# A two-block transformer kernel on one core: fixed expert lanes with weights loaded ahead in the first expert stage, and weights as the stationary operand of gate and up in the 128-row items of the second

**Trace summary.** How to read it: one execution, slowest core, us unless ns; L and a number is a source line. 1 busy time by engine, 2 the same in 40 slices (tenths; PEclk the granted TensorE clock), 3 DMA queues, 4 the chain that set the end, 5 groups by cost and what they waited for, 6 DMA issues and landing times.

```text
span 1320.7 us, 12118 instructions
## 1 busy us (share of the span) xinstructions
PE 1053.4 (80%) x4247; PEld 496.9 (38%) x4247; DVE 376.0 (28%) x863; ACT 220.0 (17%) x473; POOL 85.3 (6%) x144
## 2 busy tenths in 40 slices
PE   6999998955666665699999997899889988755554
PEld 3545542522121211145556544544444444311111
DVE  1793113241000000134703126322122221234113
ACT  2204112210000100122623121111111111100000
POOL 3000002001000000000000000101011010121000
PEclk9999997967888888899999997899999998977887
DMA  8442468239999999943788865788988898899993
GB/s 279 191 191 95 161 217 314 105 144 421 422 421 421 421 421 422 415 122 104 307 325 317 302 228 222 285 295 323 330 326 340 317 333 303 343 417 419 421 422 156
DMA packets 71432, 396.78 MB, mean 300 GB/s; under 512 B 16956, under 2 KB 19272, under 8 KB 39464
## 3 DMA queue, kind: packets, MB, share of 16 engines
q1 hardware_dynamic: 56200, 330.11, 64.2%
q0 software_dynamic: 11888, 54.19, 11.1%
q10 hardware_dynamic: 3312, 12.06, 2.2%
HBM read 347.05 MB, written 50.24 MB: 301 GB/s over the span
## 4 chain that ended last, share of the span: by engine, by line
PE 53%; DMA 37%; DVE 4%; SPq 3%; issue 2%; ACT 2%; ACTq 0%; DVEq 0%; POOLq 0%; POOL 0%
DMA wring<-in_w_pack 33%; PE bank L726 26%; PE bank L926 7%; PE bank L912 3%; PE bank L884 3%; PE bank L737 3%; PE bank L867 2%; PE bank L770 2%; DMA wring<-in_w_ada 2%; PE bank L753 1%; SPq L468 1%; PE bank L967 1%; PE bank L903 1%; DMA wring<-in_pack_z.0 1%; DMA PR<-xn_dram,token_now 1%
## 5 line engine op out<-in xcount | busy, mean ns | idle before, releaser
L726 PE MATMUL bank<-wring,hT 128*128 128x512 f32 (+3 forms) x608 | 251.7, 575 | 8.4 <-DVEq L1503 3.8
L867 PE MATMUL bank<-wring,kT 128*32 128x512 f32 x832 | 126.6, 765 | 96.3 <-DMA wring<-in_w_pack 92.0
L926 PE MATMUL bank<-wring,qT 128*128 128x512 f32 x352 | 160.8, 611 | 27.0 <-DMA wring<-in_w_pack 24.1
L726 PEld LDWEIGHTS bank<-wring,hT 128*128 128x128 f32 x608 | 114.5, 201 | 136.4 <-issue 127.6
L926 PEld LDWEIGHTS bank<-wring,qT 128*128 128x128 f32 x352 | 67.0, 196 | 107.1 <-issue 102.2
L867 PEld LDWEIGHTS bank<-wring,kT 128*32 128x32 f32 x832 | 29.5, 136 | 190.3 <-DMA wring<-in_w_pack 111.3
L912 PE MATMUL bank<-wring,PT 128*128 128x512 f32 x184 | 82.9, 593 | 1.9 <-ACT PT L1306 1.9
L884 PE MATMUL bank<-wring,kiT 128*32 128x512 f32 x416 | 58.9, 717 | 20.2 <-DMA wring<-in_w_pack 18.8
L726 PE MATMUL bank<-wring,yT 128*128 128x512 f32 x160 | 69.5, 593 | 1.6 <-issue 0.9
L1938 DVE TENSOR_TENSOR PT<-bank,PT 128x256 f32<-128x256 f32 x22 | 9.3, 424 | 214.6 <-ACT PT L1303 214.6
L1928 DVE TENSOR_SCALAR qT<-bank,gs,modc 128x128 f32<-128x128 f32 x184 | 60.8, 402 | 3.7 <-PE bank L903 3.0
(11 more groups left out here) (357 smaller groups left out, 1008.9 us busy)
## 6 DMA issues: line engine op xcount, KB each, us to landing
wring<-in_w_pack SPq DMA_DIRECT2D x178, 1024.0 KB, 20.4
wring<-in_w_pack SPq DMA_DIRECT2D x22, 2048.0 KB, 12.4
y_dram<-gateB SPq DMA_DIRECT2D x8, 4096.0 KB, 19.3
wring<-in_w_ada POOLq DMA_DIRECT2D x24, 1024.0 KB, 7.2
y_dram<-PR ACTq DMA_DIRECT2D x23, 512.0 KB, 11.6
wring<-in_pack_z.0 SPq DMA_DIRECT2D x1, 2048.0 KB, 12.4
wring<-in_pack_z.2 SPq DMA_DIRECT2D x1, 2048.0 KB, 20.6
wring<-in_pack_z.3 SPq DMA_DIRECT2D x1, 2048.0 KB, 8.7
```

The source lines that it names most:

```text
L726: mm = nc.tensor.matmul(b[:, 0:n], lhs(k, t), w[:, k, c0:c0 + n], start=(k == 0), stop=(k == nk - 1))
L867: mm = nc.tensor.matmul(bank[lane[j], 0, :], xqT[:, k, lane[j]], quad_w[:, g, j, (k % 4) * 512:(k % 4 + 1) * 512], start=(k == 0), stop=(k ...
L926: mm = nc.tensor.matmul(bank[:, 2, :], xT[:, s, k, :], item_gate_up(s)[:, k, :], start=(k == 0), stop=(k == KD - 1))
```

**Timings so far.**

- measured time, median of 3: 1326.39 us (1313.9, 1333.36, 1326.39)
- profiled execution: 1322.58 us, span 1320.7 us
- busy over the span: PE, DVE, ACT, POOL: 1053.4, 376.0, 220.0, 85.3 us
- moved by DMA: 396.78 MB, mean 300 GB/s
- granted TensorE clock, mean: 0.909 of full speed
- chain that ended last: PE 53%, DMA 37%, DVE 4%

**Reference program.**

```python
def hierarchical_moe(h, ...):                  # first block: 4 groups x 8 experts, 2 experts a token
    g_logits = hf @ wg_router + bg_router      # the group: argmax
    e_logits = hf @ we_router + be_router      # inside that group the two best experts
    top_v, top_i = lax.top_k(e_in, TOP_K_EXPERTS)
    top_w = jax.nn.softmax(top_v, axis=-1) * g_w
    ...
    for g in range(N_GROUPS):                  # D = 1024, f = EXPERT_FF = 256
        a = jnp.einsum('nd,edf->nef', hf, w_gate[g])
        b = jnp.einsum('nd,edf->nef', hf, w_up[g])
        hid = jax.nn.silu(a) * b * gates[:, g, :, None]
        out = out + jnp.einsum('nef,efd->nd', hid, w_down[g])

def moe_ffn(h, ...):                           # second block: 64 experts, 8 a token, FF 256
    ...
    hg = jnp.einsum('cd,edf->cef', xc, w_eg)
    hu = jnp.einsum('cd,edf->cef', xc, w_eu)
    a = jax.nn.silu(hg) * hu * gch[..., None]
    return jnp.einsum('cef,efd->cd', a, w_ed)
```

**Modification.** In the first expert stage every one of the 32 experts has its own lane in the first 8 quads, whatever the routing says, and rows beyond 32 of an expert go to further quads behind them. So the first quad's weights (experts 0 to 3) need no list, and their loads are issued as the parts of the ring come free: the first part behind the last use of `wq`, the third behind the last `w_ada_2` step, the second behind the last use of `wo`. The 27 `w_ada_2` steps are spread differently and end before the router. The list of tokens is built before the list of experts, and part of it before the exponentials of the router. In the items of the second stage the expert's weights are the stationary operand of gate and up (32 matmuls of 128 columns in place of 8 of 512), so the hidden activations come out transposed already; the two transposes and the copy behind them are gone, and the down matmuls follow in the same item.

```diff
@@ -489,7 +490,7 @@
                             .then_inc(E(f"moe2_gate_up_loaded{s}"), 16)
                         if again:
-                            sp.wait_ge(E("moe2_down_made"), k)
+                            sp.wait_ge(E("moe2_down_made"), k - 1)
                         sp.dma_start(item_down(s).rearrange("p k n -> p (k n)"), A["w2_pack"][bass.ds(e, 1), :, 4096:6144].rearrange("o p n -> p (o n)"))\
...
+                sp.wait_ge(E("bank_filled"), last_use("wq"))
+                for j in range(4):
+                    load_lane(1, 0, j, j)
+                sp.wait_ge(E("ada_steps_made"), ADA_GROUPS * ADA_STEPS)
+                for j in range(4):
+                    load_lane(1, 2, j, j)
+                sp.wait_ge(E("xn_ready"), 6)
+                sp.dma_start(xn_dram[1].rearrange("(t p) d -> p t d", p=P), tmp[:]).then_inc(E("xn_stored1"), 16)
+                sp.wait_ge(E("bank_filled"), last_use("wo"))
+                for j in range(4):
+                    load_lane(1, 1, j, j)
+            def later_quads():
+                def load_quad(i, experts):
+                    for g, freed in enumerate(("moe1_quad_gate_up_half", "moe1_quad_gate_up_made", "moe1_quad_down_made")):
+                        sp.wait_ge(E(freed), i)
+                        for j, e in enumerate(experts):
+                            load_lane(1, g, j, e)
+                sp.wait_ge(E("moe1_experts_listed"), 1)
+                quads_n = quad_count(sp, 1)
+                with sp.Fori(1, quads_n) as i:
+                    sp.wait_ge(E("moe1_experts_listed"), 1)
+                    load_quad(i, [sp.value_load(item_expert[0:1, bass.ds(i * 4 + j, 1)], min_val=0, max_val=E1 - 1) for j in range(4)])
+                return quads_n
+            def small_quads(pairs):
+                sp.wait_ge(E("moe2_experts_listed"), 1)
...
@@ -549,11 +575,8 @@
                         sp.dma_start(dst, src).then_inc(E("bias_loaded"), 16)
-            sp.wait_ge(E("xn_ready"), 6)
-            sp.dma_start(xn_dram[1].rearrange("(t p) d -> p t d", p=P), tmp[:]).then_inc(E("xn_stored1"), 16)
-            sp.wait_ge(E("bank_filled"), last_use("wo"))
...
             def quad_gathers(n, pairs):
-                pool.wait_ge(E(f"moe{n}_quads_listed"), 1)
-                quads_n = quad_count(pool, n)
+                listed = ("moe1_tokens_listed", "moe2_quads_listed")[n - 1]
+                pool.wait_ge(E(listed), 1)
                 if n == 1:
                     pool.wait_ge(E("xn_stored1"), 16)
+                else:
+                    quads_n = quad_count(pool, n)
                 first = 0 if n == 1 else WHOLE
...
+                    pool.wait_ge(E(listed), 1)
                     pool.wait_ge(E(taken), count)
                     pool.indirect_dma_start(xq, None, xn_dram[n], bass.IndirectOffsetOnAxis(ap=token_now[:, 0:1], axis=0))\
                         .then_inc(E(f"moe{n}_quad_rows_fetched"), 16)
@@ -677,9 +702,12 @@
...
@@ -903,41 +931,29 @@
                         tr = nc.tensor.transpose(bank[:, 6 + k // 4, (k % 4) * P:(k % 4 + 1) * P], xg[:, slot, k * P:(k + 1) * P], ident[:])
                     tr.then_inc(E("moe2_rows_turned"), 1)
-                def down(s, j):
-                    pe.wait_ge(E("moe2_hidden_copied"), j + 1)
-                    pe.wait_ge(E("moe2_result_copied"), j + 1)
-                    for half in range(2):
-                        for f in range(2):
-                            mm = nc.tensor.matmul(bank[:, half, :], hidT[:, s, f, :],
-                                                  item_down(s)[:, f, half * 512:(half + 1) * 512], start=(f == 0), stop=(f == 1))
-                    mm.then_inc(E("moe2_down_made"), 1)
                 turn_rows(0, 16)
-                pe.wait_ge(E("moe2_down_loaded1"), 16)
                 with pe.Fori(0, pairs) as i:
                     for s in range(2):
                         j = i * 2 + s
                         pe.wait_ge(E("moe2_rows_copied"), j + 1)
                         pe.wait_ge(E(f"moe2_gate_up_loaded{s}"), i * 16 + 16)
-                        for k in range(KD):
-                            mm = nc.tensor.matmul(bank[:, 2, :], xT[:, s, k, :], item_gate_up(s)[:, k, :],
-                                                  start=(k == 0), stop=(k == KD - 1))
+                        for f in range(4):
+                            for k in range(KD):
+                                mm = nc.tensor.matmul(bank[:, 2, f * P:(f + 1) * P], item_gate_up(s)[:, k, f * P:(f + 1) * P], xT[:, s, k, :],
+                                                      start=(k == 0), stop=(k == KD - 1))
                         mm.then_inc(E("moe2_gate_up_made"), 1)
                         turn_rows(1 - s, i * 16 + 16 * (s + 1))
-                        if s == 1:
-                            pe.wait_ge(E("moe2_down_loaded0"), i * 16 + 16)
-                        down(1 - s, j)
                         pe.wait_ge(E("moe2_hidden_made"), j + 1)
-                        for f in range(2):
-                            tr = nc.tensor.transpose(bank[:, 3, f * P:(f + 1) * P], hid[:, s, f * P:(f + 1) * P], ident[:])
-                        tr.then_inc(E("moe2_hidden_turned"), 1)
-                    pe.wait_ge(E("moe2_down_loaded1"), i * 16 + 16)
-                down(1, pairs * 2)
+                        pe.wait_ge(E(f"moe2_down_loaded{s}"), i * 16 + 16)
+                        pe.wait_ge(E("moe2_result_copied"), j + 1)
+                        for half in range(2):
+                            for f in range(2):
+                                mm = nc.tensor.matmul(bank[:, half, :], hidT[:, s, f, :],
+                                                      item_down(s)[:, f, half * 512:(half + 1) * 512], start=(f == 0), stop=(f == 1))
+                        mm.then_inc(E("moe2_down_made"), 1)
                 return pairs
             zero_w = qT[:, 0, 0:P]
...
@@ -1064,49 +1080,54 @@
             copied(pe, "ypT.1")
             copied(pe, "dsa.yT.1")
             for t in range(2):
-                both_columns("wout", ("wout.0", "wout.1"), tok(yT), t, (0, 0))
+                for n in range(2):
+                    linear(f"wout.{n}.{t}", f"wout.{n}", tok(yT), t)
+                    ada_steps(1)
             for t in range(2):
                 turn_half_x("xT2", tmp, "xn_ready", 3 + t, t)
                 ada_steps(2)
                 copied(pe, f"xT2.{2 * t + 1}")
                 linear(f"wq.{t}", "wq", tok(hT), t)
-            ada_steps(5)
+            ada_steps(1)
             pe.wait_ge(E("rows_ready"), ready_value("qm"))
             for t in range(2):
                 turn(f"qmT.{t}", [Z[:, t, j * P:(j + 1) * P] for j in range(4)])
             mod_turned(0)
+            ada_steps(2)
             copied(pe, "qmT.1")
             for t in range(2):
                 scores("mem", t, lambda h, t: qT[:, h, t * P:(t + 1) * P], lambda h, nk: kmT[:, h, 0:nk], XH, S, False)
-            ada_steps(9)
+            ada_steps(5)
             for t in range(2):
                 probs_turned("mem", t, XH, S)
+                ada_steps(1)
                 outputs("mem", t, mem_v, XH, XD, S)
             mod_turned(1)
             for t in range(2):
                 outputs_turned("mem", t)
+                ada_steps(1)
             gate_spread(0)
             gate_spread(1)
             copied(pe, "mem.yT.1")
             for t in range(2):
-                both_columns("wo", ("wo", "wo"), tok(yT), t, (0, 512))
+                for n in range(2):
+                    linear(f"wo.{n}.{t}", "wo", tok(yT), t, c0=512 * n, n=512)
+                    ada_steps((2, 3, 2, 0)[2 * t + n])
             pe.wait_ge(E("router_loaded"), 32)
             for t in range(2):
                 turn_half_x("xT3", tmp, "xn_ready", 5 + t, t)
-                ada_steps(3)
                 copied(pe, f"xT3.{2 * t + 1}")
                 b = opened(f"route1.{t}")
                 for k in range(KD):
                     mm = nc.tensor.matmul(b[:, 0:36], tok(hT)(k, t), rw1[:, k, :], start=(k == 0), stop=(k == KD - 1))
                 closed(mm)
-            ada_steps(3)
+            mod_turned(2)
+            gate_spread(2)
+            gate_spread(3)
             ranked(1)
-            mod_turned(2)
             slabs_started(1)
-            gate_spread(2)
+            tokens_listed(1)
             experts_turned(1)
-            gate_spread(3)
-            tokens_listed(1)
             copied(pe, "gate.3")
             quads(1, None)
...
@@ -1302,10 +1323,6 @@
                         act.wait_ge(E("moe2_gate_up_made"), j + 2)
                         nc.scalar.activation(sil[:, s, :], bank[:, 2, 0:FF], ACT.Silu).then_inc(E("moe2_silu_made"), 1)
                         results(j, s, i * 16 + 16)
-                        act.wait_ge(E("moe2_hidden_turned"), j + 1)
-                        nc.scalar.activation(hidT[:, s, :, :], bank[:, 3, 0:2 * P].rearrange("p (a b) -> p a b", a=2), ACT.Copy)\
```

(135 more changed lines are left out.)

51 lines of the change are left out of this document (22 added, 29 removed).

**Estimate beforehand.** The prediction took the first expert stage as bound by DMA and the items as near DMA's limit, with PE busy 265 of 295 us. 1326 - 25 - 18 = 1283, stated as 1285 us, range 1262 to 1312.

**Outcome.** Faster: a run takes 3.4% less time than it did.

The kernel after takes 1280.06 us (median of 4 runs, 1278.55 to 1281.53) against 1326.16 us before (4 runs, 1313.9 to 1333.36): ratio 0.9662, 95% interval 0.9588 to 0.9735. The profiled executions have spans of 1277.3 and 1320.7 us, 43.4 us apart.

What follows compares the result with a forecast made beforehand.

Steps and rivals of the forecast that it cites:

- First stage: bound by DMA, and eight quads in both kernels: First expert stage: DMA share 1.01 at 422 GB/s from 301 to 554 us; fixed lanes also need 8 quads.
- First stage, 25 us: First expert stage: first quad arrives during routing, the other seven take 219 us, ending near 524 us against 549.
- when the stream starts again: First expert stage: token list about 10 us earlier, then some 13 us of work; seven-quad stream starts near 305 us.
- The modulation steps bring little by being spread: Modulation steps: spreading them moves PE work more than it removes any; no size given.
- Items, 15 us and 3 beside it: Second-stage items: 12.2 us each in place of 12.9, 15 us over 22 items, about 3 us beside it: 18 us.
- close to its limit: Second-stage items: 319 GB/s at DMA share 0.87; DMA at full share would not allow much more gain.
- one item among four: Items' sum: weights asked for some 4 us earlier, beside gate and up at 7.1 to 8.2 us, transposes, dummy down.
- The transposes and the dummy down matmuls: Second-stage items: the transposes (0.6 us) and one dummy group of down matmuls (3.5 us) go.
- The strongest way to the other side: Items: weight loads don't hide, gate and up costs 12 us, 110 us added, about 1400 us; slower by over 2%: 0.08.

**Why the prediction was right, and which of its terms were not.**

The forecast was 1285 us, from 25 us in the first expert stage and 18 us in the items of the second. Measured were 1280.06 us against 1326.16, ratio 0.9662 (0.9588 to 0.9735). The direction and the total were right; the first term was too large by 6 to 8 us and the second too small by about as much. That the two errors nearly cancelled is luck.

**The main cause.** The larger part is the items of the second expert stage, 25.5 us when they are changed alone (1295.74 against 1321.26 us), and there it is the order in which SyncE asks for weights. Before, the wait for the down matmuls of an item stood ahead of the next gate and up load: in one item that load went out at 923.84 us though its part of the ring was free from 918.05 us, and the chain of waits ran through its landing. With the old wait put back in the kernel after, 31 us came back (1311.41 us). With the old matmuls and only the order of the loads changed, the kernel before fell by 23.4 us (1297.83 us), and from the first to the last gate and up TensorE was busy 249.6 of 249.9 us. The second part is the first quad of the first stage, loaded during the routing: 16.7 us alone (1304.53 against 1321.26 us), and nearly all of it gone when just those loads were held back to the list of experts (1296.73 us).

**First stage: bound by DMA, and eight quads in both kernels.** Right. The stream of the other seven quads runs at 422 GB/s with the DMA engines busy throughout (a share of 1.01), and the chain of waits passes eight times through a quad's down matmuls in this stage, before and after; gate and up of the quads have 832 records on both pages, 64 a quad, for 13 quads over both stages.

**First stage, 25 us.** The forecast took 25 us off this stage, with the first quad loaded during the routing. Too large: the last weights land 18.6 us earlier (530.3 against 548.9) and the stage ends 16.9 us earlier. The step that failed is when the stream starts again. I had put it near 305 us, and it is 309.8. GpSimd took up the token list at 294.1 us and not near 291.5, and from the list to the first freed weights it took 15.7 us, not 13. In those lie 6.07 us for eight matmuls that open the accumulators: the granted clock is 0.50 from 283 to 301 us, the 1.2 GHz level, a stretch in which TensorE was busy for 6 of 18 us; the same eight took 3.67 us behind the items, 2.4 us less. They also stand behind the list of experts, which is now built after the token list. The stream itself took 220.5 us; my sum had 219, though 92 MB at 422 GB/s are 218. The gain is then simple to read: 12.6 MB less in the stream (30 us at 422 GB/s, or 254.3 - 220.5 = 33.8 us as the two streams measured), less the 15.3 us by which the stream starts later than the old one (309.8 against 294.5).

**The modulation steps bring little by being spread.** Right as far as TensorE's time goes: the router's matmuls end at 274.2 us, before at 273.3, and with the steps moved but the first quad's loads held back the kernel took 1296.73 us, no less than with the new items alone (1295.74). But the step left out what hangs on the end of the modulation. In the kernel before its last step waited for its load until 276.7 us and its matmuls ended at 280.5; ScalarE copied the result and only then came to the exponentials of the router, for which VectorE waited 4.1 us:

```profile
280.60 0.60 ACT L1340 ACTIVATE kmT_vm<-bank 128x512 f32<-128x512 f32 x1 [20.69 <-PE bank L970]
281.21 1.28 ACT L1409 ACT_TABLE_LOAD   x1
```

In the kernel after that copy runs at 262.6 us and the exponentials are done at 280.3, before VectorE needs them (286.2). The earlier end of the modulation is thus a part of the earlier token list, and it frees the part of the ring into which a third of the first quad is loaded ahead, from 262.6 us on. How much of the gain is due to it, no run shows.

**Items, 15 us and 3 beside it.** The forecast had 12.2 us an item in place of 12.9. Too small: the items changed alone brought 25.5 us. The starts of gate and up lie 11.87 us apart on the average, not 12.2, against 12.88 before: (1077.2 - 828.0) / 21 and (1117.8 - 847.2) / 21. Two steps were mis-sized. Gate and up in 64 records takes 7.16 us, the low end of my 7.1 to 8.2. And I held DMA to be close to its limit; it went from 317 to 345 GB/s between the first and the last gate and up, and to 349 in the run with the old matmuls and the new order. The share of 0.87 had a cause that the share alone does not show, a load that was asked for 5.8 us after its part of the ring was free, where it is now asked for after 0.8 us. I had these earlier loads in the sum as one item among four; in the loop from the first to the last gate and up they bring 28.6 us by themselves, more than the 22.5 us of the whole change (278.5, 249.9 and 256.0 us).

**The transposes and the dummy down matmuls.** Taking them off TensorE is not where the time came from. With the order of the loads alone the loop took 249.9 us from first to last gate and up, with the new form and the new place of down besides 256.0. With the old form and down in the same item the items were 12.41 us apart against 11.77, so the new form pays only because down stands right behind it.

**The strongest way to the other side** was that weight loads would not hide behind matmuls of 128 columns, 0.19 us a record. They hide: 7.16 us over 64 records is 0.112 us each, where 16 records of 512 columns take 6.87 us. That is 0.29 us an item more, not 5. The Trainium skill, TensorE: Matmul & The Clock Gate, section Back-to-back issue gap, says that the spacing in a stream of weight loads and matmuls is set by both, pipelined. The trace agrees with the pipelining; of a spacing set by the weight loads it shows little, as four times as many of them for the same columns cost 4%.

**What stays open.** The runs on the order of the loads and on the old form are single runs; their item times come from the traces, and the kernel before scattered from 1317 to 1330 us beside them, so their totals are good to some us only. The kernel with only the order changed has a loop 6.1 us shorter than the new items, yet takes 2.1 us more than the kernel with the new items and the old first stage (1297.83 against 1295.74 us). The two traces show where the lead goes: the weights of the last quads go out 0.2 us behind the last gate and up in the new form (at 1101.9 us), but 4.2 us behind it with only the order changed (at 1100.5 us), after the last down weights and a wait of 3.7 us for down matmuls, and in both the last weights land at 1263.0 us. The old matmuls and the new order of loads together with the early first quad weren't tried.

**What to carry to other kernels.**

An engine that issues loads one after the other holds back, with a wait for one buffer, every load behind it: here 5.8 us at a load of gate and up, and 23 to 31 us over 22 items. Before calling a loop bound by bandwidth at a share of 0.87, look at when each load is issued and since when its buffer was free. Loading the first block ahead is worth that block's transfer time less the time by which the stream then starts later, so the path from the list to the first freed buffer has to be short as well. A change of operand form that takes work off an engine is worth only what stood open on the chain: here 0.64 us an item.

**What the hardware showed that I had not expected.**

- Float32 matmuls of 128 columns, each with weights of its own, ran at 0.112 us a record for 64 in a row, against 0.429 us for 512 columns.
- The 2 MB loads landed in 9.5 us in place of 12.4 (medians) while the items moved more a second: 345 in place of 317 GB/s.
- The eight accumulator matmuls took 6.07 us where they began in a stretch with a granted clock of 0.50, and 3.67 us in the same kernel later on.
